# The experts' front: query panels set between mixing panels, and the first unit's picks handed out in two halves

### Which function is being tuned?

```python
        mixed = jax.nn.sigmoid(g_rnn) * y_rnn + jax.nn.sigmoid(g_att) * y_att
        h = h + mixed @ w_out[l]
        h = h + _peer(_rmsnorm(h, norm2_g[l]), peer_wq[l], peer_keys1[l], peer_keys2[l], peer_u[l], peer_v[l])
...
    def one_chunk(xt):                                   # 128 tokens
        q = (xt @ w_q).reshape(BLOCK, PEER_HEADS, PEER_QDIM)          # 8 heads, 256
        s1 = jnp.einsum('chd,nd->chn', q[..., :half], keys1).astype(jnp.float32)
        s2 = jnp.einsum('chd,nd->chn', q[..., half:], keys2).astype(jnp.float32)
        t1, i1 = lax.top_k(s1, PEER_TOPK)                             # 16 of 128
        t2, i2 = lax.top_k(s2, PEER_TOPK)
        cand = (t1[..., :, None] + t2[..., None, :]).reshape(BLOCK, PEER_HEADS, PEER_TOPK * PEER_TOPK)
        cidx = (i1[..., :, None] * PEER_NKEYS + i2[..., None, :]).reshape(BLOCK, PEER_HEADS, PEER_TOPK * PEER_TOPK)
        ts, sel = lax.top_k(cand, PEER_TOPK)                          # 16 of 256
        idx = jnp.take_along_axis(cidx, sel, axis=-1)
        g = jax.nn.softmax(ts, axis=-1)
        act = jax.nn.gelu(jnp.einsum('chkd,cd->chk', u[idx], xt))
        coef = (g * act.astype(jnp.float32)).astype(xt.dtype)
        return jnp.einsum('chk,chkd->cd', coef, v[idx])
```

### What was edited?

The projection panels of the first token half move from the end of the mixing stage to the head of the expert stage. After each panel but the first, TensorE forms the contribution of the feature tile before it to both first query panels (`follow`), which stay open in two PSUM banks until the eighth tile. The wait for the query weights stands behind the first mixing panel. In the first unit VectorE turns the best eight candidates into row indices and signals them (`first_routed`) before it searches for the other eight; GpSimd starts its first eight gathers on that signal and the next eight on `routed`. In the other units the order of the picks stays, apart from one small subtraction that now stands at the end.

```diff
@@ -1954,10 +1954,6 @@
             panel("att", m, OT, KT, T, bank=bank).then_inc(*core.used_now(key))
             panel("ga", m, tokens, KT, T, first=T, bank=bank).then_inc(*full(key))
             core.used_by(("ga", m), key)
-        pe.wait_ge(mixed_ready.handle, KT)
-        for m in range(KT):
-            bank = claim(pe, ("mix", 0, m))
-            panel("mix", m, tiles(Y, T)[:, :, 0:P], KT, P, bank=bank).then_inc(*full(("mix", 0, m)))
 
     @block.scalar
     def _(act):
@@ -2204,12 +2200,6 @@
             nc.vector.tensor_tensor(ST[:, at], bank[:, 0:T], SG[:, at], ALU.mult).then_inc(*free(key))
             copied(dve, key)
             nc.vector.tensor_tensor(Y[:, at], share[m], ST[:, at], ALU.add).then_inc(*mixed_ready.up())
-        for m in range(KT):
-            key = ("mix", 0, m)
-            bank = filled(dve, key)
-            nc.vector.tensor_tensor(x[:, m, 0:P], x[:, m, 0:P], bank[:, 0:P], ALU.add).then_inc(*free(key))
-            copied(dve, key)
-            nc.vector.tensor_scalar(g.n2[:, m, 0:P], x[:, m, 0:P], vec("norm2", m), None, ALU.mult).then_inc(*g.gained.up())
 
     @block.gpsimd
     def _(pool):
@@ -2309,7 +2299,7 @@
         sig(n) for n in ("keys_loaded", "row_loaded", "early_loaded", "squared", "deviated", "scale"))
     routed, exped, weighed, dotted, activated, coef_ready = (
         sig(n) for n in ("routed", "exp", "weighed", "dotted", "activated", "coef"))
-    used, diag_ready = sig("used"), sig("diag")
+    used, diag_ready, first_routed = sig("used"), sig("diag"), sig("first_routed")
     landed = [sig(f"landed{n}") for n in range(len(places))]
     half_summed, final_sq, mean_sq, final_dev, inverse, weighted, out_ready, last_ready, stored = (
         sig(n) for n in ("half_summed", "final_sq", "mean_sq", "final_dev", "inverse", "weighted", "out", "last", "stored"))
@@ -2344,14 +2334,34 @@
             spare[0] += 1
             return claim(pe, key, 4 + spare[0] % 4)
 
+        def first_rows(m, k, t):
+            bank = core.banks[core.bank_at["wq", m, t][0]]
+            return nc.tensor.matmul(bank[:, 0:P], g.first_wq[:, m * SLOT + k * P:m * SLOT + (k + 1) * P],
+                                    n2[:, k, t * P:(t + 1) * P], start=k == 0, stop=k == KT - 1)
+
+        def mix_first(m):
+            key = ("mix", 0, m)
+            bank = claim(pe, key, m % 4)
+            slot = core.weights(pe, ("mix", m))
+            for k in range(KT):
+                mm = nc.tensor.matmul(bank[:, 0:P], slot[:, k * P:(k + 1) * P], g.mixed[:, k, 0:P], start=k == 0, stop=k == KT - 1)
+            mm.then_inc(*full(key))
+
+        def follow(k):
+
+            pe.wait_ge(g.gained.handle, k + 1)
+            for m in range(FIRST):
+                mm = first_rows(m, k, 0)
+                if k == KT - 1:
+                    mm.then_inc(*full(("wq", m, 0)))
+
         def first_query(m, t):
             key = ("wq", m, t)
-            bank = take(key)
+            take(key)
             for k in range(KT):
                 if m == 0:
-                    pe.wait_ge(g.gained.handle, KT + 1 if t else k + 1)
-                mm = nc.tensor.matmul(bank[:, 0:P], g.first_wq[:, m * SLOT + k * P:m * SLOT + (k + 1) * P],
-                                      n2[:, k, t * P:(t + 1) * P], start=k == 0, stop=k == KT - 1)
+                    pe.wait_ge(g.gained.handle, KT + 1)
+                mm = first_rows(m, k, t)
             mm.then_inc(*full(key))
 
         def mix_second(quad):
@@ -2397,9 +2407,15 @@
                     mm = nc.tensor.transpose(bank[:, i * P:(i + 1) * P], src[:, 4 * quad + i, t * P:(t + 1) * P], cst("ident"))
                 mm.then_inc(*full(key))
 
+        pe.wait_ge(g.mixed_ready.handle, KT)
+        for m in range(FIRST):
+            take(("wq", m, 0))
+        mix_first(0)
         pe.wait_ge(g.first_loaded.handle, 16 * FIRST)
-        first_query(0, 0)
-        first_query(1, 0)
+        for m in range(1, KT):
+            mix_first(m)
+            follow(m - 1)
+        follow(KT - 1)
         pe.wait_ge(keys_loaded.handle, 16)
         scores(0)
         turn("n2", n2, 0)
@@ -2592,23 +2608,43 @@
                 yield
             lk(nc.vector.tensor_tensor(tiles(w[2], TOPK), by_row(top[0]), by_column(top[1]), ALU.add))
             yield
-            yield from top16(w[2], w[3], unit(chosen, n), sel)
-            nc.vector.tensor_scalar(digit_u[:, 0:TOPK], sel, 4, None, ALU.logical_shift_right)
-            lk(nc.vector.tensor_scalar(digit_u[:, TOPK:2 * TOPK], sel, 15, None, ALU.bitwise_and))
-            lk(nc.vector.tensor_copy(digit, digit_u))
-            nc.vector.tensor_scalar(unit(weight, n), unit(chosen, n), unit(chosen, n)[:, 0:1], None, ALU.subtract)
+            if n == 0:
+                yield from first_picks()
+            else:
+                yield from top16(w[2], w[3], unit(chosen, n), sel)
+                yield from picks(n, 0, TOPK)
+            nc.vector.tensor_scalar(unit(weight, n), unit(chosen, n), unit(chosen, n)[:, 0:1], None, ALU.subtract).then_inc(*routed.up())
+            dve.wait_ge(routed.handle, n + 1)
+
+        def picks(n, a, b):
+
+            nc.vector.tensor_scalar(digit_u[:, a:b], sel[:, a:b], 4, None, ALU.logical_shift_right)
+            lk(nc.vector.tensor_scalar(digit_u[:, TOPK + a:TOPK + b], sel[:, a:b], 15, None, ALU.bitwise_and))
+            lk(nc.vector.tensor_copy(tiles(digit, TOPK)[:, :, a:b], tiles(digit_u, TOPK)[:, :, a:b]))
             yield
             for i in range(2):
-                lk(nc.vector.tensor_tensor(tiles(w[i], TOPK), by_row(digit[:, i * TOPK:(i + 1) * TOPK]),
-                                           by_column(cst("iota")), ALU.is_equal))
+                hot = tiles(w[i], TOPK)[:, a:b, :]
+                lk(nc.vector.tensor_tensor(hot, digit[:, i * TOPK + a:i * TOPK + b].unsqueeze(2).to_broadcast([P, b - a, TOPK]),
+                                           cst("iota").unsqueeze(1).to_broadcast([P, b - a, TOPK]), ALU.is_equal))
                 yield
-                lk(nc.vector.tensor_tensor(tiles(w[i], TOPK), tiles(w[i], TOPK), by_column(at_f[i]), ALU.mult))
+                lk(nc.vector.tensor_tensor(hot, hot, at_f[i].unsqueeze(1).to_broadcast([P, b - a, TOPK]), ALU.mult))
                 yield
-                lk(nc.vector.tensor_reduce(lead if i == 0 else index_f, tiles(w[i], TOPK), AX.X, ALU.add))
+                lk(nc.vector.tensor_reduce((lead if i == 0 else index_f)[:, a:b], hot, AX.X, ALU.add))
                 yield
-            nc.vector.scalar_tensor_tensor(out=unit(index, n), in0=lead, scalar=float(NK), in1=index_f, op0=ALU.mult,
-                                           op1=ALU.add).then_inc(*routed.up())
-            dve.wait_ge(routed.handle, n + 1)
+            lk(nc.vector.scalar_tensor_tensor(out=unit(index, n)[:, a:b], in0=lead[:, a:b], scalar=float(NK), in1=index_f[:, a:b],
+                                              op0=ALU.mult, op1=ALU.add))
+
+        def first_picks():
+
+            best = unit(chosen, 0)
+            lk(nc.vector.max(best[:, 0:8], w[2]))
+            lk(nc.vector.max_index(sel[:, 0:8], best[:, 0:8], w[2]))
+            yield from picks(0, 0, 8)
+            dve.sem_inc(*first_routed.up())
+            lk(nc.vector.match_replace(w[3], best[:, 0:8], w[2], -3e38))
+            lk(nc.vector.max(best[:, 8:16], w[3]))
+            lk(nc.vector.max_index(sel[:, 8:16], best[:, 8:16], w[3]))
+            yield from picks(0, 8, TOPK)
 
         def weigh(n):
             dve.wait_ge(exped.handle, n + 1)
@@ -2647,6 +2683,12 @@
             dve.wait_ge(deviated.handle, t + 1)
             nc.vector.reciprocal(rstd[:, t:t + 1], rstd[:, t:t + 1]).then_inc(*scale_ready.up())
 
+        for m in range(KT):
+            key = ("mix", 0, m)
+            bank = filled(dve, key)
+            nc.vector.tensor_tensor(x[:, m, 0:P], x[:, m, 0:P], bank[:, 0:P], ALU.add).then_inc(*free(key))
+            copied(dve, key)
+            nc.vector.tensor_scalar(g.n2[:, m, 0:P], x[:, m, 0:P], vec("norm2", m), None, ALU.mult).then_inc(*g.gained.up())
         for _ in route(0):
             pass
         scale(0)
@@ -2702,7 +2744,11 @@
     @block.gpsimd
     def _(pool):
         for i in range(N * TOPK):
-            if i % TOPK == 0:
+            if i == 0:
+                pool.wait_ge(first_routed.handle, 1)
+            if i == TOPK // 2:
+                pool.wait_ge(routed.handle, 1)
+            if i and i % TOPK == 0:
                 pool.wait_ge(routed.handle, i // TOPK + 1)
             if i == 0:
                 pool.wait_ge(g.rows_reloaded.handle, 32)
```

### What did one profiled run look like?

How to read it: one execution, slowest core, us unless ns; L and a number is a source line. 1 busy time by engine, 2 the same in 40 slices (tenths; PEclk the granted TensorE clock), 3 DMA queues, 4 the chain that set the end, 5 groups by cost and what they waited for, 6 DMA issues and landing times.

```text
span 1437.3 us, 19059 instructions
## 1 busy us (share of the span) xinstructions
PE 1292.8 (90%) x7204; PEld 840.5 (58%) x7204; DVE 847.1 (59%) x2093; ACT 423.6 (29%) x974; POOL 294.2 (20%) x269
## 2 busy tenths in 40 slices
PE   7999999999999999999999989999877877777776
PEld 3445899986579878887888544444333333333222
DVE  7526865556663246232114967777777777777654
ACT  1214123212261136363003243333322322222212
POOL 0000000000000100000003344447445444344420
PEclk9999999999999999999999999999999999999999
DMA  9444000344324334332467999999999999999995
GB/s 317 154 149 145 18 3 3 117 133 130 106 96 153 114 128 147 125 113 70 158 220 269 420 421 421 422 420 421 421 421 421 421 421 422 421 421 422 421 422 214
DMA packets 68970, 367.95 MB, mean 256 GB/s; under 512 B 9295, under 2 KB 12751, under 8 KB 35793
## 3 DMA queue, kind: packets, MB, share of 16 engines
q0 software_dynamic: 37152, 269.50, 45.2%
q1 hardware_dynamic: 31586, 96.99, 20.5%
q10 hardware_dynamic: 144, 0.26, 0.0%
HBM read 365.67 MB, written 1.06 MB: 255 GB/s over the span
## 4 chain that ended last, share of the span: by engine, by line
PE 64%; DMA 24%; DVE 8%; ACT 2%; issue 1%; SPq 0%; DVEq 0%; ACTq 0%
PE bank L1785 16%; PE bank L2431 11%; DMA cst<-peer_in,arena 10%; DMA arena<-peer_in,arena 10%; DMA row<-peer_in,arena 5%; PE bank L455 4%; PE bank L2377 3%; PE bank L1323 3%; PE bank L593 3%; PE bank L1403 2%; PE bank L435 2%; PE bank L509 2%; PE bank L1380 2%; PE bank L774 2%; DVE arena L2672 1%
## 5 line engine op out<-in xcount | busy, mean ns | idle before, releaser
L2431 PE MATMUL bank<-arena 128*128 128x512 f32 x584 | 273.3, 608 | 67.9 <-ACT arena L2535 67.9
L2431 PEld LDWEIGHTS bank<-arena 128*128 128x128 f32 x584 | 108.7, 194 | 220.2 <-issue 219.9
L1785 PE MATMUL bank<-arena,ring 128*128 128x256 f32 (+2 forms) x1104 | 232.2, 371 | 1.4 <-DVE arena L2206 1.4
L1785 PEld LDWEIGHTS bank<-arena,ring 128*128 128x128 f32 x1104 | 198.9, 190 | 30.9 <-DVE arena L2206 1.8
L2672 DVE CUSTOM_DVE_ANT_0 arena<-arena 128x1024 f32<-128x1024 f32 x146 | 177.1, 1223 | 59.8 <-DMA arena<-peer_in,arena 59.4
L2717 POOL DMA_INDIRECT arena<-peer_in,arena x146 | 168.3, 1153 | 185.2 <-PE bank L2431 162.5
L2535 ACT ACTIVATE arena<-cst,arena 128x128 f32<-128x128 f32 x256 | 88.9, 394 | 133.2 <-DVE arena L2621 129.1
L2527 ACT ACTIVATE arena<-arena 128x2 f32<-128x2 f32 x129 | 38.0, 295 | 264.2 <-DVE arena L2672 264.0
L2431 PE MATMUL bank<-ring,arena 128*128 128x512 f32 x160 | 77.2, 623 | 22.9 <-ACT arena L2535 22.9
L2717 POOL DMA_INDIRECT row<-peer_in,arena x18 | 19.3, 1070 | 313.5 <-DVE arena L2609 275.9
L2219 POOL COPY arena<-arena 64x2176 f32<-64x2176 f32 x2 | 4.0, 1992 | 372.0 <-DVE arena L2077 371.9
(11 more groups left out here) (395 smaller groups left out, 1945.9 us busy)
## 6 DMA issues: line engine op xcount, KB each, us to landing
ring<-stream_in SPq DMA_DIRECT2D x155, 512.0 KB, 3.6
ring<-stream_in SPq DMA_DIRECT2D x8, 384.0 KB, 5.5
arena<-stream_in SPq DMA_DIRECT2D x6, 512.0 KB, 7.1
arena<-peer_in,arena POOLq DMA_INDIRECT x146, 33.2
row<-rows_in SPq DMA_DIRECT2D x4, 512.0 KB, 17.8
cst<-cst_in SPq DMA_DIRECT2D x1, 1868.0 KB, 16.7
row<-rows_in POOLq DMA_DIRECT2D x2, 512.0 KB, 7.6
cst<-rg_w_in SPq DMA_DIRECT2D x1, 1024.0 KB, 7.3
```

The costliest lines, as they stand in the source:

```text
L1785: mm = nc.tensor.matmul(bank[:, first:first + width], slot[:, at + k * cols:at + (k + 1) * cols], src[:, k, :], start=k == 0, stop=k == kt ...
L2431: mm = nc.tensor.matmul(core.banks[2 * t + b][:, :], diag[i % ND], value_half(i, b), start=False, stop=last)
```

### What were the times without the change?

| | |
|---|---|
| median of 3 runs | 1439.82 us (1437.7 to 1444.82) |
| profiled execution, its own time | 1439.42 us |
| its span in the profile | 1437.3 us |
| granted TensorE clock, mean | 0.99 |
| PE busy | 1292.8 us (90%) |
| DVE busy | 847.1 us (59%) |
| ACT busy | 423.6 us (29%) |
| POOL busy | 294.2 us (20%) |
| HBM, mean over the span | 255 GB/s |

### What was predicted before the run?

The prediction took the full transfer engines as the bound, the end following their unused rate before the gathers. 4.0 + 0.3 - 0.9 = 3.4 us later than the 1439.8 us median gave 1443.2 us, between 1438.5 and 1447.0 us.

### What happened to the run time?

New time over old: 1.004, so close to no change.

| | before | changed |
|---|---|---|
| median of 5 runs each | 1439.63 us (1437.7 to 1444.82) | 1445.19 us (1443.75 to 1446.07) |
| ratio of the times | | 1.004, 95% interval 1.0030 to 1.0051 |
| span in the profile | 1437.3 us | 1443.2 us |
| mean granted clock | 0.99 | 0.98 |

The changed kernel is 5.6 us slower. The forecast was 3.4 us slower, at 1443.2 us.

What follows compares the result with a forecast made beforehand.

Steps and rivals of the forecast that it cites:

- The end follows the idle time of the transfer engines before the gathers: Before the expert-row gathers: the end follows what the engines leave unused there, about 0.4 of the rate at 766 to 768 us.
- The interleave saves nothing, since TensorE is full in both orders: Mixing (14.56 us) and two query panels (3.81 us) on TensorE: interleaving keeps the same matmuls, so it saves nothing.
- VectorE's add and gain behind the last tile: Last feature tile of the mixing: VectorE's add and gain now come behind it, about 0.3 us more.
- A stall of 4.0 us, from the landing of the loads in the trace of before: TensorE after one mixing panel: waits from 741.0 us for query weights landing at 745.0 us, a stall of 4.0 us.
- The picks in halves bring the first gather 2.3 us forward, which is worth about 0.9 us: First unit's picks on VectorE: first eight 2.3 us less, filling only the unused 0.4, about 0.9 us off the end.
- The strongest way to the other side: Row-buffer refills come 4 us later too, the gather queue runs dry once, 1449 us; slower was given 0.08.

### Why the direction and the cause were right and the size was not

**The main cause is the wait for the query weights behind the first mixing panel.** The changed kernel took 1445.19 us against 1439.63 us. With that wait moved behind the fourth panel, and with the split picks and interleaving from the fifth panel on kept, it took 1439.28 us, 1.0007 of the kernel before (0.9999 to 1.0016). With the new order alone, without the split picks, it took 1445.17 us. So wait and clock behind it make the loss, and neither the interleave nor the picks do.

- *The end follows the idle time of the transfer engines before the gathers.* Right in the main. In both kernels they run at a share of 1.01 and 421 GB/s from 1050 to 1400 us. Between about 21 and 41 us after the start of the mixing the changed kernel moved 33 and 277 GB/s where the kernel before moved 175 and 346, which is 5.0 us of transfers at 421 GB/s. The Trainium skill's page "DMA: Bandwidth & Descriptors", section "Where 436 GB/s comes from", gives 435 GB/s as the ceiling of one core's transfer engines, and about 358 GB/s as the limit of transfers between HBM and SBUF; the trace's 421 GB/s of gathers from HBM lies close below the first and above the second, and here the measurement decides.
- *The interleave saves nothing, since TensorE is full in both orders.* Right in its sum, wrong in two details. The forecast charged 0.3 us for VectorE's add and gain behind the last tile. With the wait filled by other matmuls, which took 3.60 us, the scores (VectorE's first search in them) came 3.63 us later than before, so the order cost 0.03 us. And TensorE was not quite full before: it paused 0.43 us ahead of the query panels. With the wait behind the fourth panel this pause was gone, and the scores came 0.5 us earlier than before.
- *A stall of 4.0 us, from the landing of the loads in the trace of before.* Right in kind; TensorE stood still for 3.58 us in the changed kernel and for 2.60 us in the execution with the new order alone. In the changed kernel the second mixing panel started 5.63 us after the first; with the wait filled, the next matmuls started 1.89 us after it. So the wait pushed the front back by 3.74 us.
- *What was left out: the clock.* This is the step that mis-sized the sum. The forecast took every matmul at its old duration. Behind the 3.58 us of standing still the granted clock was 0.63 and 0.52 in the next two stretches of 2 us, mostly the 1.2 GHz level, and one mixing panel took 2.88 us instead of 1.95. With the standing still filled by matmuls the clock stayed at 1.00, and from the panel behind the wait to the scores it took 18.24 us instead of 19.87, which is 1.63 us less. The Trainium skill's page "TensorE: Matmul & The Clock Gate", section "HAM oscillation — how this bites in real kernels", describes the same order of things: a wait for a transfer, and then matmuls at half clock; the trace agrees with its 0.63 and 0.52.
- *The picks in halves bring the first gather 2.3 us forward, which is worth about 0.9 us.* The first part is right: measured alone, the gather came 2.26 us earlier. The gain is not shown: the time was 1.0004 of before (0.9991 to 1.0017). The forecast took the unused part of the transfer engines from the rate, 248 of 421 GB/s. By their busy share in the same stretch, 0.79, only a fifth was unused, which would make the gain about 0.5 us; the runs do not tell 0.9 from 0.5 or from nothing.

The sum with the measured terms, for the front: 3.74 us of waiting, 1.63 us of lower clock and 0.03 us for the order make the 5.40 us by which the scores were late, where the forecast had 4.0 + 0.3. Taking off the forecast's own gain for the picks leaves 5.4 - 0.9 = 4.5 us, still 1.1 us short of the 5.6 us measured; where these come from stays open.

In the two profiles the loss can be followed through the transfers, to about 2 us. In the changed kernel the mixing started 0.7 us later on the span's clock; this shift stands there already at 148 us, far ahead of the changed code (the same panel starts at 148.08 against 147.39 us). The front left 5.0 us of transfers undone, and between 860 and 920 us the gathers ran below the full rate (411, 419, 404 and 405 GB/s in stretches of 15 us, against 421, 419, 422 and 422), which is 1.6 us at 421 GB/s: 7.3 us together. From 1400 us on it had 422 x 20 + 130 x 23 against 376 x 20 + 42 x 17 still to move (GB/s times us), which is 7.6 us more at 421 GB/s. Yet the last dot product on VectorE started only 5.85 us later (1433.50 against 1427.65), and from there to the last store it took 6.9 us in both. So the missing 1.7 us lie in the last gathers and not in the work behind them. Why the gathers dipped at 860 us was not tested.

The early shift stands in the profiles of all four kernels with a new order on TensorE, between 0.2 and 1.7 us, and not in that with the split picks alone. Whether it belongs to the change or to those executions was not tested. Without it the spans are 5.2 us longer than before in the changed kernel, 3.9 us with the new order alone, 4.0 us with the wait filled, and 0.5 us shorter with the wait behind the fourth panel; the scores came 5.4, 4.3 and 3.6 us later and 0.5 us earlier. So in these four the end follows the scores to within about 0.4 us, with and without the split picks. With the split picks alone the span was 1.8 us shorter though the scores had not moved. One profile does not tell whether that is the gain of the picks or the spread of the executions.

The strongest way to the other side was that the refills of the row buffers come late and let the queue of gathers run dry. The dip at 860 us may be that in small, which was not tested. It was not the main part of the loss: with the wait behind the fourth panel the dip was larger, 1.8 us of transfers, and the time was that of the kernel before.

### What carries over to other kernels?

When work is pulled forward, look up the landing time of every transfer that it now meets first: a load that is issued 3 us before the new wait and takes 6 us to land had been hidden by 15 us of other work. Price a stall on TensorE with the clock behind it: here 3.6 us of standing still cost 5.4 us in the front. And where everything behind runs at the limit of the transfers, price an earlier start by the idle share of the transfer engines at that moment and not by the whole time gained: a first gather 2.26 us earlier left no gain that the times show (1.0004 of before, 0.9991 to 1.0017).

### What did the runs show that was not expected?

The clock also fell behind a shorter pause, but not in every kernel. Ahead of the transposes of the second token half TensorE stands still for 2.11 us in all six kernels, and the query panels of that half follow. They took 3.74 us in the kernel before, with the picks alone and with the filled wait. In the changed kernel, and with the wait behind the fourth panel, they took 5.36 us. This is the line of the latter:

```profile
777.94 5.36 PE L2339 MATMUL bank<-arena 128*128 128x128 f32 x32
```

and this its clock:

```profile
778.00:780.00 2.00, 2.00 (x12) 2.00 (x12) 0.49 (x2) 0.79 (x2) 1.63 (x2) 0.52 1.01 418
780.00:782.00 2.00, 2.00 (x13) 2.00 (x13) 1.11 (x1) 0.28 (x1) 0.53 (x1) 0.63 1.03 428
```

With the new order alone the clock fell there too (0.50 from 784 to 786 us). So behind the same pause the clock was kept in three profiles and lost in three. There is one profile of each kernel, so whether the order of instructions or the single execution decides it stays open. The three kernels in which it fell were 0.6 to 1.8 us of transfers short of the full rate between 860 and 920 us, the other three 0.0 to 0.3 us; that the one follows from the other was not tested.
